# Queries, keys, merged heads and second-norm tiles transposed by DMA in a diffusion transformer layer

## What was changed

From the projected tile 6 on, the queries and keys are transposed by a transposing DMA from `qk_bf` straight into `qT` and `kT`; so are the merged heads of blocks 0 to 26 (`MP`), and the second-norm tiles of feed-forward blocks 2 to 7. TensorE keeps the rest. VectorE's copies from PSUM go with the transposes; the key gain is applied in SBUF, and shift and scale of the second norm become eight operations on 512 columns, in place. The squares of the second norm from tile 4 on are taken in the feed-forward part from the reloaded tile. The sums over partitions of the late modulation columns ride in the free part of chunk 1's bank, and those of the gate move into the feed-forward part. Many waits of TensorE are carried by the first matmul of a group in place of a wait instruction ahead of it. In the diff `pe.on` and `pe.free` attach such a wait.

```diff
+class Weights(Once):
+
+
+    def __init__(self, engine):
+        super().__init__(engine)
+        self.held = {}
+
+    def on(self, instruction, sem, value):
+
+        if value > max(self.reached.get(id(sem), 0), self.held.get(id(sem), 0)):
+            self.held[id(sem)] = value
+            instruction.wait_op(sem, value, "sem-ge")
+        return instruction
+
+    def free(self, instruction, before):
+
+        return instruction if before is None else self.on(instruction, before[0], before[1])
...
+            def transpose_heads(x):
+                i = x - 2
+                sp.wait_ge(s_S, G0[i - RQ + 1])
+                sp.wait_ge(s_qk, x + 1)
+                e.dma_start_transpose(out=qT[:, i % RQ], in_=qk_bf[:, 0:1024]).then_inc(d_qT, 16)
+                sp.wait_ge(s_S, G0[min(NT, i - RK + 3)])
+                e.dma_start_transpose(out=kT[:, i % RK], in_=qk_bf[:, 1024:1664]).then_inc(d_kT, 16)
+
+            def transpose_merged(m):
+                sp.wait_ge(s_OP, 2 * m)
+                sp.wait_ge(s_mA, m + 1)
+                sp.wait_ge(s_mB, m + 1)
+                e.dma_start_transpose(out=mT[:], in_=m_bf[:]).then_inc(d_mT, 16)
...
+                if XP <= it - 1 < NX:
+                    transpose_heads(it - 1)
+                if 0 <= m < MP:
+                    transpose_merged(m)
...
+            def transpose_xn2(t):
+                nxt, tt = divmod(t, 4)
+                sp.wait_ge(s_pu, (nxt - 1) * NJ)
+                sp.wait_ge(s_xn2, t + 1)
+                e.dma_start_transpose(out=xn2T[nxt % 2][:, :, tt * 128:(tt + 1) * 128], in_=xn2[:]).then_inc(d_xn2T, 16)
...
                     if tt == 1 and blk + 1 < NB:
-                        load_xin(4 * blk + 6)
-                        load_xin(4 * blk + 7)
+                        for i in range(4):
+                            if blk >= 1:
+                                transpose_xn2(4 * blk + 4 + i)
+                            if i < 2:
+                                load_xin(4 * blk + 6 + i)
...
             def chunk(x, c):
                 width = 256 if c == 1 else 512
                 c0 = (1280, 0, 1792, 256, 768)[c]
-                bank = banks.take(pe, ("chunk", x, c), s_eC, c_count(x, c))
+                bank, before = banks.take(("chunk", x, c), s_eC, c_count(x, c))
                 pe.wait_ge(s_eT0, x // 2 + 1)
                 pe.wait_ge(s_eT1, x // 2 + 1)
                 for k in range(8):
                     pe.wait_ge((s_castq if c in (0, 2) else s_castk)[k], 1)
                     mm = e.matmul(bank[:, 0:width], xnT[(x // 2) % 2][:, k, (x % 2) * 128:(x % 2 + 1) * 128],
                                   w_in[:, k, c0:c0 + width], start=(k == 0), stop=(k == 7))
+                    if k == 0:
+                        pe.free(mm, before)
                     if k == 3 and c != 1:
                         yield
+                if c == 1 and 16 <= x < 20:
+                    mm = late_columns(bank, x - 16)
...
             def out_projection(m, h):
-                bank = banks.take(pe, ("out", m, h), s_x, 2 * m + h + 1)
-                pe.wait_ge(s_emT, m + 1)
+                bank, before = banks.take(("out", m, h), s_x, 2 * m + h + 1)
+                if m < MP:
+                    pe.wait_ge(d_mT, 16 * (m + 1))
+                else:
+                    pe.wait_ge(s_emT, m + 1 - MP)
                 pe.wait_ge(s_fold, 8)
                 for k in range(8):
                     mm = e.matmul(bank[:], mT[:, k, :], w_out[:, k, h * 512:(h + 1) * 512], start=(k == 0), stop=(k == 7))
+                    if k == 0:
+                        pe.free(mm, before)
...
             def pieces(it):
 
-                return 16 + 2 * (it % 2 and it < NX - 1) + (it == 16) + 2 * (it == 21) 
+                return 13 + 2 * (it <= LAG) + (it - LAG - 1 >= MP) + 2 * (it % 2 and it < NX - 1)
...
-                if 2 <= xq < NX:
-                    query_transposes(xq)
-                yield
+                if it <= LAG:
+                    if 2 <= xq < NX:
+                        query_transposes(xq)
+                    yield
                 if it >= LAG:
                     yield from chunk(x, 3) if x < NX else idle(2)
                 if it <= LAG:
                     if 0 <= xq < NX:
                         key_transposes(xq)
                     yield
-                if 0 <= m < NT:
+                if MP <= m < NT:
                     merge_transposes(m)
-                yield
+                    yield
                 yield from chunk(x, 4) if x < NX else idle(2)
...
             def scores(G):
                 n, _, kind, src, t, _ = FLAT[G]
                 dst = pss[G % 2]
-                pe.wait_ge(s_P, G - 1)
                 pe.wait_ge(s_g1, 1)
-                pe.wait_ge(s_eQX, n + 1)
+                pe.wait_ge(s_eQX, min(n + 1, XP - 2))
+                pe.wait_ge(d_qT, 16 * (n + 3 - XP))
                 pe.wait_ge(s_eQY, t + 3 if src == "tile" else 2)
                 q = qT[:, n % RQ]
                 if kind == "A":
-                    k = kTa[:, t % RK, :] if src == "tile" else kcTa[:, t * 128:(t + 1) * 128]
+                    k = kT[:, t % RK, 0, :] if src == "tile" else kcT[:, t, 0, :]
                     for g in range(2):
                         rows = slice(64 * g, 64 * g + 64)
-                        mm = e.matmul(dst[:, g * 512:(g + 1) * 512].rearrange("p (j i) -> p j i", j=4), k[rows], q[rows, 0:4, :], start=True, stop=True)
+                        mm = e.matmul(dst[:, g * 512:(g + 1) * 512].rearrange("p (j i) -> p j i", j=4), k[rows], q[rows, 4:8, :], start=True, stop=True)
+                        if g == 0:
+                            pe.on(mm, s_P, G - 1)
...
+                    if first and h == 0 and kind == "A":
+                        pe.on(mm, s_oB, n)
+                    elif first and h == 0:
+                        pe.on(mm, s_oA, n + 1)
...
-                    pe.wait_ge(s_sg, J - 1)
                     pe.wait_ge(d_wg[g], 16)
                     for k in range(8):
                         mm = e.matmul(pg[J % 2], wg[g][:, k, jj * 128:(jj + 1) * 128], xn2T[blk % 2][:, k, :], start=(k == 0), stop=(k == 7))
+                        if k == 0:
+                            pe.on(mm, s_sg, J - 1)
                     mm.then_inc(s_pg, 1)
-                    pe.wait_ge(s_hid, J - 1)
                     pe.wait_ge(d_wu[g], 16)
                     for k in range(8):
                         mm = e.matmul(pu[J % 2], wu[g][:, k, jj * 128:(jj + 1) * 128], xn2T[blk % 2][:, k, :], start=(k == 0), stop=(k == 7))
+                        if k == 0:
+                            pe.on(mm, s_hid, J - 1)
                     mm.then_inc(s_pu, 1)
 
                     if blk == 0 and j == 1:
                         merge_transposes(NT - 1)
+                    if blk == 0 and j == 6:
+                        late_gate()
                     if blk == 0 and j in (2, 3):
                         for _ in out_projection(NT - 1, j - 2):
                             pass
-                    if j % 5 == 4 and blk + 1 < NB:
-                        xn2_transposes(4 * blk + 4 + j // 5)
+                    if blk == 0 and j in (5, 9, 14, 18):
+                        xn2_transposes(4 + (5, 9, 14, 18).index(j))
...
+            def second_norm(t):
+                for i in (t, t + 1):
+                    act.wait_ge(s_x2sq, i)
+                    act.on(e.activation(junk[:], xin[i % 2][:], AF.Square, scale=D ** -0.5, accum_out=ms3[:, i:i + 1]),
+                           d_xin[i % 2], 16 * (i // 2 + 1)).then_inc(s_x2sq, 1)
+                roots3(t, t + 2)
...
+                    if blk + 1 < NB and j in (1, 10):
+                        second_norm(4 * blk + 4 + 2 * (j == 10))
...
             def take_queries(x):
                 i, src = x - 2, banks6[TURN["queries", x]]
                 dve.wait_ge(s_castq[1], 1)
-                if i >= RQ:
-                    dve.wait_ge(s_S, G0[i - RQ + 1])
                 dve.on(e.tensor_copy(qT[:, i % RQ].rearrange("p j t -> p (j t)"), bf(src)), s_QX, i + 1).then_inc(s_eQX, 1)
 
             def take_keys(x):
-                i, src = x - 2, banks6[TURN["keys", x]]
+                i = x - 2
                 dve.wait_ge(s_gc, 2)
-                if i >= RK:
-                    dve.wait_ge(s_S, G0[min(NT, i - RK + 3)])
-                a = kTa[:, i % RK, :] if i >= 0 else kcTa[:, x * 128:(x + 1) * 128]
-                b = kTb[:, i % RK] if i >= 0 else kcTb[:, :, x * 128:(x + 1) * 128]
-                dve.on(e.tensor_copy(a, bf(src)[:, 0:128]), s_QY, x + 1)
-                e.tensor_scalar(b, bf(src)[:, 128:640].rearrange("p (j t) -> p j t", j=4), gBc[:], None, ALU.mult).then_inc(s_eQY, 1)
+                if x >= XP:
+                    dve.on(e.tensor_scalar(kT[:, i % RK, 1:5], kT[:, i % RK, 1:5], gBc[:], None, ALU.mult), d_kT, 16 * (x + 1 - XP)).then_inc(s_eQY, 1)
+                    return
```

(87 more changed lines are left out.)

156 lines of the change are left out of this document (69 added, 87 removed).

## The computation

```python
h = _modulate(_rms_norm(x, norm1_g), sh1, sc1)            # sh, sc, g from silu(c) @ w_mod + b_mod
q_a, k_a, v_a, q_b, k_b, v_b = _in_proj(h, w_in)          # and the same for the context
q_a, k_a = (_axial_rope(_rms_norm(t, g), rows, cols) for each)
q_b, k_b = (_rms_norm(t, g) for each)
o_a = _window_gqa_latent(q_a, k_a, v_a, k_ac, v_ac, sink) # 128-query blocks, |i-j| <= 128, and context
o_b = _neighbourhood_latent(q_b, k_b, v_b, k_bc, v_bc, rpb)  # 8 x 16 window on the 64-wide grid, and context
x_new = x + g1 * (concat(_rms_norm(o_a, on_a), _rms_norm(o_b, on_b)) @ w_out)
h2 = _modulate(_rms_norm(x_new, norm2_g), sh2, sc2)
out = x_new + g2 * ((silu(h2 @ w_gate) * (h2 @ w_up)) @ w_down)
```

## The kernel as it stood

| | |
|---|---|
| time, median of 3 runs | 1841.78 us (1840.75 to 1842.15) |
| the profiled execution: time, span of its slowest core | 1843.31 us, 1841.8 us |
| spans of the eight cores | 1830.8 to 1841.8 us |
| busy: TensorE matmul, VectorE, ScalarE, GpSimd | 1682.5, 925.0, 783.0, 54.8 us |
| chain that ended last | PE 61%, ACT 16%, issue 9%, DVE 8%, DMA 6% |
| attention loop: first to last start of 8 head scalings (L1239) | 507.3 to 680.4 us, so 24.7 us a tile |
| plain DMAs of 512 KB, median from issue to landing | 2.6 to 5.3 us |

### Profiler output for the unedited kernel

One profiled execution on the slowest core, in us unless ns is written; L12 is line 12 of the kernel. 1 busy time (PEld: TensorE's weight loads), 2 busy tenths in 40 slices (PEclk: granted clock), 3 DMA queues, 4 the chain that ended last, 5 costly groups with the idle time before them and its releaser, 6 DMA issues.

```text
span 1841.8 us, 31973 instructions; the slowest of 8 cores (1830.8 to 1841.8 us)
## 1 busy us (share of the span) xinstructions
PE 1682.5 (91%) x12313; PEld 844.2 (46%) x12538; DVE 925.0 (50%) x1673; ACT 783.0 (43%) x1352; POOL 54.8 (3%) x69
## 2 busy tenths in 40 slices
PE   5887888888888888887889999999999999999999
PEld 2444444454444544444444444444444444444444
DVE  1377788878867777775333332333323333233212
ACT  2467788878878888887420110101101011011010
POOL 0110000000000000010100000000000000000000
PEclk9898999999999999997999999999999999999999
DMA  9873233332235122149581202012021120210101
GB/s 276 284 186 105 84 118 119 118 115 88 73 88 108 66 73 73 50 106 191 116 173 53 85 1 105 33 46 91 2 102 36 46 84 10 92 46 23 69 0 69
DMA packets 60883, 165.83 MB, mean 90 GB/s; under 512 B 5440, under 2 KB 22464, under 8 KB 60736
## 3 DMA queue, kind: packets, MB, share of 16 engines
q1 hardware_dynamic: 43904, 144.04, 23.4%
q0 software_dynamic: 16832, 19.73, 7.7%
HBM read 149.92 MB, written 33.55 MB: 100 GB/s over the span
## 4 chain that ended last, share of the span: by engine, by line
PE 61%; ACT 16%; issue 9%; DVE 8%; DMA 6%; SPq 1%; ACTq 0%; DVEq 0%
PE p_po L964 16%; PE p_pss L946 16%; PE p_pss L941 16%; ACT t_P L1170 8%; PE p_fb L777 3%; PE p_fb L742 3%; DMA t_stage<-w_mod 1%; PE p_po L889 1%; DVE t_ms L1232 1%; PE p_pss L868 1%; ACT t_junk L977 1%; ACT t_sq L1025 1%; ACT t_junk L1053 1%; PE p_pss L698 1%; DVE t_P L1269 1%
## 5 line engine op out<-in xcount | busy, mean ns | idle before, releaser
L1184 ACT ACTIVATE t_sg<-p_pss 128x512 f32<-128x512 f32 x176 | 105.1, 597 | 783.4 <-PE p_pss L941 766.3
L1170 ACT ACTIVATE t_P<-p_pss 128x1024 bf16<-128x1024 f32 x378 | 378.7, 1017 | 115.9 <-PE p_pss L862 61.8
L946 PE MATMUL p_pss<-t_xn2T,t_wu 128*128 128x512 bf16 x1380 | 331.5, 380 | 7.3 <-DVE t_actT L1519 5.7
L941 PE MATMUL p_pss<-t_xn2T,t_wg 128*128 128x512 bf16 x1374 | 330.2, 380 | 1.8
L1519 DVE TENSOR_TENSOR t_actT<-p_pss,t_sg 128x512 bf16<-128x512 f32 x176 | 121.7, 691 | 411.0 <-PE p_pss L946 404.5
L964 PE MATMUL p_po<-t_wd,t_actT 128*128 128x512 bf16 x1381 | 303.8, 379 | 1.4
L742 PE MATMUL p_fb<-t_w_in_bf,t_xnT 128*128 128x512 bf16 (+1 forms) x1084 | 247.1, 360 | 13.1 <-issue 7.4
L946 PEld LDWEIGHTS p_pss<-t_xn2T,t_wu 128*128 128x128 bf16 x1408 | 138.0, 98 | 173.0 <-issue 7.8
L964 PEld LDWEIGHTS p_po<-t_wd,t_actT 128*128 128x128 bf16 x1408 | 137.7, 98 | 166.1
L941 PEld LDWEIGHTS p_pss<-t_xn2T,t_wg 128*128 128x128 bf16 x1408 | 136.7, 98 | 159.6 <-issue 1.0
L1529 DVE TENSOR_TENSOR t_tmp<-p_po,t_g_bc 128x512 f32<-128x512 f32 x64 | 44.3, 691 | 219.0 <-PE p_po L964 219.0
(11 more groups left out here) (153 smaller groups left out, 1471.3 us busy)
## 6 DMA issues: line engine op xcount, KB each, us to landing
t_stage<-w_mod SPq DMA_DIRECT2D x24, 1024.0 KB, 9.4
t_xt<-x SPq DMA_DIRECT2D x32, 512.0 KB, 5.3
t_xres<-x SPq DMA_DIRECT2D x32, 512.0 KB, 4.2
xs_scratch<-t_xres SPq DMA_DIRECT2D x32, 512.0 KB, 2.6
t_xin<-xs_scratch SPq DMA_DIRECT2D x32, 512.0 KB, 4.5
t_xrs<-xs_scratch SPq DMA_DIRECT2D x32, 512.0 KB, 3.8
out<-t_xrs SPq DMA_DIRECT2D x32, 512.0 KB, 2.6
t_wf<-w_in SPq DMA_DIRECT2D x8, 640.0 KB, 17.4
```

What stands on the lines that cost most here:

```text
L941: mm = e.matmul(pg[J % 2], wg[g][:, k, jj * 128:(jj + 1) * 128], xn2T[blk % 2][:, k, :], start=(k == 0), stop=(k == 7))
L946: mm = e.matmul(pu[J % 2], wu[g][:, k, jj * 128:(jj + 1) * 128], xn2T[blk % 2][:, k, :], start=(k == 0), stop=(k == 7))
L1170: act.on(e.activation(P[:, G % RP, :], pss[G % 2][:], AF.Exp), s_S, G + 1).then_inc(s_P, 1)
L1184: act.on(e.activation(sg[:], pg[J % 2], AF.Silu), s_pg, J + 1).then_inc(s_sg, 1)
```

## Forecast, written ahead of the run

No engine saturated in the attention loop, where engines wait for each other in turn; TensorE saturated in feed-forward. Gains 14 + 24 + 3 = about 41 us, less perhaps 4 us of DMA waits, gave 1804 us, range 1775 to 1850.

## Timing with the edit

Run time went up by 1.1%.

The changed kernel takes 1861.17 us (1859.67 to 1864.37) against 1841.26 us, a ratio of 1.0111 with a 95% interval of 1.0093 to 1.0128: 19.9 us slower.

A forecast was written before the change was run, and what follows sets the result against it.

The forecast's parts named there:

- 14 us of gain in the feed-forward part: Feed-forward: 192 second-norm transposes, 14.6 us busy, leave saturated TensorE for DMA; gain about 14 us.
- 24 us in the attention loop: Attention loop: lighter TensorE, VectorE and ScalarE save 16 to 32 us over 27 tiles, entered as 24 us.
- 3 us for waits carried by matmuls: TensorE: waits carried by matmuls let weights load during the wait, a few us more, entered as 3 us.
- 4 us for waits for DMA: Whole kernel: new waits for DMA take perhaps 4 us off the summed gain.
- The step that failed: Attention loop: three engines each lighter by 1.0 to 1.7 of 24.7 us give 0.6 to 1.2 us per tile.
- Queries and keys have an iteration of slack: Attention loop: transposed queries and keys have an iteration to land; merged heads only about 4 to 6 us.
- The squares: Feed-forward: second-norm squares move in on ScalarE, busy only 20.9 of 200 us there.
- The busy time of 76 ns a transpose: TensorE: price per transpose from 13.4/176; with 80 ns for others, 1.6 us per attention tile.
- The rival: Attention loop: quarter-rate transposing DMA, merged heads 3 us late, loop pays 80 us, ending near 1885 us; slower 0.18.

## Looking back

### Why the prediction was wrong

It forecast 1804 us (1775 to 1850), with a chance of 0.77 for faster; the kernel takes 1861.2 us against 1841.3 us. The forecast added 14 us of gain in the feed-forward part, 24 us in the attention loop and 3 us for waits carried by matmuls, and took off 4 us for waits for DMA. The traces show 10.7 us of gain in feed-forward blocks 1 to 6, and losses of 9.7 us in the loop, 9.0 us between its end and the first SiLU, and 9.7 us in block 0.

**The main cause.** The step that failed was that, as TensorE, VectorE and ScalarE all lose 1.0 to 1.7 us of work a tile, the loop would run 0.6 to 1.2 us a tile faster. The loop got 0.4 us a tile slower, 9.7 us in all. TensorE does most of its work in a list of pieces (half a projection chunk, a group of transposes) that is spread by count over the 12 score slots of an iteration. Taking the two turns of the query and key transposes off the list (13 pieces in an even iteration, where 15 would have stood with them) moved projection pieces back against ScalarE's list, which kept its copies where they were. In even iterations the third chunk was finished one slot too late: TensorE had nothing to fill its 1.2 us wait for VectorE's division, ScalarE stood before the copy of that chunk, and its exponentials, for which TensorE's scores wait, slid back. ScalarE's wait before these copies grew from 1.9 to 32.3 us between 300 and 750 us, TensorE's waits for exponentials before scores from 9.1 to 28.6 us in the loop, and even iterations from 22.7 to 25.0 us. Two empty turns put back, and nothing else, brought the changed kernel from 1861.2 to 1828.1 us. The converse: with queries and keys on TensorE again, the kernel took 1806.7 us with their turns and 1833.3 us without them. The lists' relative position is worth 27 to 33 us, more than the whole difference of 19.9 us. These runs show that the places of the pieces are the cause; that the loss passes through this one copy is read from the traces and was not tried by itself.

**DMA waits.** The prediction allowed 4 us for them. With queries and keys by DMA the kernel took 21 to 28 us longer than with the same number of pieces and these on TensorE. 10 to 12 us of this lie behind the loop, in one stall that the prediction had excluded by "Queries and keys have an iteration of slack": the keys of the last tile shared the DMA engines with the feed-forward weights and landed after 16.9 us. VectorE reached their gain in its fixed order long before the scores needed them, and TensorE lost 13 us. With the weights held until these keys had landed, the stretch from the last head scaling to the first SiLU shrank from 91.2 to 77.0 us. The 9 to 16 us in the loop go with TensorE's waits for merged heads (15.1 against 4.5 us at 13 pieces, 7.4 against 1.6 us at 15), whose DMAs stand in one queue behind those of the queries and keys, and with its clock: at 13 pieces the loop had 44.0 us at the lower of the two granted levels with these DMAs and 4.1 us without, at 15 pieces 11.5 and 4.6 us. They are not spread evenly. At 15 pieces 5.6 of the 8.8 us stand in the first six of the 27 iterations, and with them 7.2 of the 7.4 us of waits for merged heads; at 13 pieces these six have 7.5 of 15.7 us. How the cost divides between waits and clock was not tried. The clock is no explanation of the main cause: the kernel with queries and keys on TensorE and 13 pieces took 26.5 us longer than with 15, with only 4.1 of its loop's 651.0 us at the lower level.

**The squares.** That ScalarE, busy 20.9 of 200 us in the feed-forward part, has room for the second norm's squares was true of the steady blocks and wrong for block 0. Its first squares stood at step 1, before the SiLU that TensorE needs, and their tiles were reloaded beside 1 MB weight loads (14.6 us to landing for the second). ScalarE waited 18.8 us, TensorE 13 us, and block 0 grew from 123.9 to 133.6 us. With the squares five steps later block 0 took 119.1 us and the kernel 1846.6 us.

**Feed-forward transposes.** The direction was right and the size near: 14 us forecast, 10.7 us measured (115.75 to 113.96 us in each of six blocks). The busy time of 76 ns a transpose was too high a price: 1.8 us for 32 of them is 56 ns each, if all of it is theirs. The waits that matmuls carry changed in the same blocks and were not tried by themselves, but where TensorE still transposes, in block 0, eight transposes also take 0.45 us in the chain that ended last. At 56 ns the 21 transposes of a tile in the loop are worth 1.2 us, an estimate, and not 1.6.

**The rival.** It held that a transposing DMA runs at a quarter of the plain rate, so that merged heads land 3 us late in each tile and the kernel takes about 1885 us. It had the outcome by the wrong mechanism. TensorE waited 15.1 us for merged heads in 27 tiles, not 80. A 128x1024 transposing DMA lands in 2.8 us (merged heads) or 4.5 us (queries) in the median, while plain DMAs of twice the bytes take 2.6 to 3.9 us beside it. The Trainium skill (VectorE: DVE Perf Modes, The three transpose paths) gives 1309 ns for one 128x128 block by DMA. Such times don't add up over blocks here: eight blocks in 2.8 to 4.5 us are 350 to 560 ns each. What came very late did so beside other traffic. The Trainium skill (DMA: Bandwidth & Descriptors, Issuing engines are not separate DMA queues) says that DMAs started by different engines run on the same 16 DMA engines and interleave; the trace agrees, with 16.9 us for a key transposition beside the weights and 3.7 us as the median of the loop.

**Left out.** Where the separate partition sums stood, single long iterations are gone (31.4 to 23.4 us for the one with the gate's sums). Nothing in the prediction counted this, and no run tried it alone. The waits carried by matmuls, "a few us", were not tried by themselves either, and no run shows that term.

### What to carry to other kernels

Where engines run fixed lists that are interleaved by count, taking work off one list moves its other pieces against the other lists: keep the places, or re-time every list, and look first for an engine that now waits in order for a piece that used to be early. A busy sum can't show it; the iteration times by parity and one engine's wait before its copies did. Before an operation that waits for a DMA is put into an in-order list, ask what other traffic is in flight at its first and at its last turn: both stalls of 13 us were at such an end, one for the keys of the last tile, one for the first reloaded tile of the feed-forward part.

### What was not expected of the hardware

Transposing DMAs are quick to land and dear in packets: the kernel went from 60,883 to 162,971 packets, those under 512 B from 5,440 to 107,665, and between 500 and 700 us the DMA engines' busy share rose from 0.33 to 0.49 for 28 GB/s more. Issuing one took SyncE 1.2 to 1.3 us in the lines below (up to 2.3 us in other iterations on this core), against 0.33 us for a plain one, and 3.2 and 5.5 us for the queries and keys of the last tile, while the weights were loading:

```profile
638.38 0.33 SPq L519 DMA_DIRECT2D t_xres<-x  x1
...
639.18 1.23 SPq L529 DMA_TRANSPOSE t_qT<-t_qk_bf  x1
...
640.47 1.26 SPq L531 DMA_TRANSPOSE t_kT<-t_qk_bf  x1
```

After the 13 us stall in block 0 TensorE's granted clock was 0.51 from 945 to 955 us, so nearly all of that time at the lower of its two levels (1.2 and 2.4 GHz). So this stall cost more than its length: without it block 0 was 14.5 us shorter, not 12.4 us (the stall as the mean of the cores), and never at the lower level.
